# Spreading the gate rows over the partitions: from a DMA round trip through HBM to TensorE products with the identity

### Which function is being tuned?

```python
p_sh1, p_sc1, p_g1, p_sh2, p_sc2, p_g2 = adaln(c_ctx, w_ada[layer], b_ada[layer])
s_sh1, s_sc1, s_g1, s_sh2, s_sc2, s_g2 = adaln(c, w_ada[layer], b_ada[layer])
...
xp = xp + p_g1 * yp      # yp: Hyena and mLSTM (layer 0) or attention (layer 1)
xs = xs + s_g1 * ys
...
xp = xp + p_g2 * fp      # fp: dense SwiGLU (layer 0) or top-2-of-8 expert SwiGLU (layer 1)
xs = xs + s_g2 * fs
```

### What does the change do?

The round trip is taken out. VectorE writes each feature column of `modc`, repeated 128 times, into `Gb` itself (two copies of 128 x 1024 for each gate); TensorE multiplies each 128 x 128 block of it, held as weights, with the identity into four PSUM banks (16 products for each gate, 64 in all); ScalarE copies the four banks back into `Gb`. The four gates are made inside the first out projection, in the first chunk of the dense SwiGLU, in the first pair of the qkv projection, and in chunks 1 and 2 of the first expert. ScalarE's order around the first out projection is changed too.

```diff
@@ GpSimd
-            pool.wait_ge(gt_w, 16)
-            spread_gates(0)
-            pool.wait_ge(x_l, inputs_split(2))
-            spread_gates(1)
...
-            pool.wait_ge(x_l, inputs_split(3))
-            spread_gates(2)
-            pool.wait_ge(hr_mm, 4)
-            spread_gates(3)
@@ ScalarE
-            def gate_rows_out():
-                eng.wait_ge(gt_m, 1)
-                sc.copy(gate_turned, bank[3][0:64, 256:256 + P]).then_inc(gt_r, 1)
-                eng.wait_ge(gt_r, 1)
-                eng.dma_start(gate_rows.rearrange("s g (k p) -> (s g k) p", p=P), gate_turned).then_inc(gt_w, 16)
+            def gate_rows_out(s):
+                for q in range(4):
+                    eng.wait_ge(gbm, 4 * s + q + 1)
+                    sc.copy(Gb[:, q // 2, 512 * (q % 2):512 * (q % 2) + 512], bank[4 + q][:, :]).then_inc(gbt, 1)
...
-            stage_rows(2)
-            high(OUT[0])
-            high(OUT[1])
-            take_turned(1, None)
-            gate_rows_out()
-            high(OUT[2])
-            high(OUT[3])
-            high(FF0)
-            high(FF0 + 1)
             eng.wait_ge(cs_t, 3)
             eng.dma_start(o["C"][0, 0]...
             eng.dma_start(o["n"][0, 0]...
+            high(OUT[0])
+            stage_rows(2)
+            high(OUT[1])
+            take_turned(1, None)
+            high(OUT[2])
+            gate_rows_out(0)
+            high(OUT[3])
+            high(FF0)
+            high(FF0 + 1)
...
                 chunk(FFN0, c)
+                if c == 0:
+                    gate_rows_out(1)
...
                 if b == 0:
+                    gate_rows_out(2)
...
                     chunk(f, t)
+                    if r == 0 and e == 0 and c in (1, 2):
+                        for q in (2 * c - 2, 2 * c - 1):
+                            eng.wait_ge(gbm, 12 + q + 1)
+                            sc.copy(Gb[:, q // 2, 512 * (q % 2):512 * (q % 2) + 512], bank[2 + q % 2][:, :]
+                                    ).then_inc(gbt, 1)
@@ VectorE
+            def gate_source(s):
+                l, part = s // 2, 2 + 3 * (s % 2)
+                for g in range(G):
+                    ins = v_.tensor_copy(Gb[:, g, :].rearrange("p (k n) -> p k n", k=KD),
+                                         bc(modc[:, l, part, :, g], P))
+                ins.then_inc(gbs, 1)
...
-            for l in range(2):
-                for i in range(2):
-                    ins = v_.tensor_copy(gate_cols[:, 2 * l + i], modc[:, l, 2 + 3 * i].rearrange("p k g -> p g k"))
-            ins.then_inc(gt_c, 1)
+            gate_source(0)
             low(OUT[2])
             add_projection(0, 0)
...
             low(FF0 + 2)
+            gate_source(1)
             for c in range(NCH):
                 chunk(FFN0, c)
...
             low(QKV0 + 2)
+            gate_source(2)
...
                     router_gates()
+                    gate_source(3)
@@ TensorE
+            def gate_rows(s):
+                eng.wait_ge(gbs, s + 1)
+                for q in range(4):
+                    for j in range(4):
+                        c = 512 * (q % 2) + P * j
+                        ins = mm(bank[4 + q][:, P * j:P * j + P], Gb[:, q // 2, c:c + P], ident, True, True)
+                    ins.then_inc(gbm, 1)
...
                         if n == 0 and h == 0:
-                            eng.wait_ge(gt_c, 1)
-                            pe.transpose(bank[3][0:64, 256:256 + P], stage[:, 0:64], ident).then_inc(gt_m, 1)
+                            wait_inputs(1, 1)
+                            gate_rows(0)
...
                 wide(FFN0, c, 1)
+                if c == 0:
+                    wait_inputs(2, 1)
+                    gate_rows(1)
+                if c == 1:
+                    eng.wait_ge(gbt, 8)
...
                 in_pair(15 + 2 * b, QKV0 + 2 * b)
+                if b == 0:
+                    gate_rows(2)
                 if b == 1:
+                    eng.wait_ge(gbt, 12)
...
                         if e:
                             combine(n - 1, e - 1, c - 1)
+                        elif r == 0:
+                            eng.wait_ge(gbs, 4)
+                            if c == 2:
+                                eng.wait_ge(gbt, 14)
+                            for q in (2 * c - 2, 2 * c - 1):
+                                for j in range(4):
+                                    at = 512 * (q % 2) + P * j
+                                    ins = mm(bank[2 + q % 2][:, P * j:P * j + P], Gb[:, q // 2, at:at + P], ident,
+                                             True, True)
+                                ins.then_inc(gbm, 1)
```

More of the change, by code:

```diff
@@ L226, in trunk @@
         sinb = ar(0, 1024).rearrange("p (i n) -> p i n", i=8)
-        gate_cols = stage[:, 0:64].rearrange("p (s g k) -> p s g k", s=4, g=G)
-        gate_turned = stage[0:64, P:2 * P]
-        gate_rows = nc.dram_tensor("gate_rows", (4, G, D), F32, kind="Internal").ap()
         rowq = hy1[0:ROWS, :, :].rearrange("p i n -> p (i n)").rearrange("p (i n) -> p i n", i=16)
@@ L341, in trunk @@
         iz_ok = sem("hyena_gated")
[L342 to L346, removed]
+        gbs = sem("gate_broadcast_source")
+        gbm = sem("gate_broadcast_made")
+        gbt = sem("gate_broadcast_taken")
         ro_t = sem("out_projection_taken")
@@ L708, in _ @@
                          ).then_inc(ld_mg, 16)
-            def spread_gates(s):
-                for g in range(G):
-                    gp.dma_start(Gb[:, g, :], gate_rows[s, g:g + 1, :].to_broadcast([P, D])).then_inc(gb_l, 16)
-            pool.wait_ge(gt_w, 16)
-            spread_gates(0)
-            pool.wait_ge(x_l, inputs_split(2))
-            spread_gates(1)
             pool.wait_ge(resid, 2)
@@ L1230, in add_projection @@
                     low(ahead[0])
-                eng.wait_ge(gb_l, 32 * (s + 1))
+                eng.wait_ge(gbt, 4 * (s + 1))
                 for i in range(4):
@@ L1521, in _ @@
             hidden_low(FFN0, NCH - 1)
-            eng.wait_ge(gb_l, 64)
+            eng.wait_ge(gbt, 8)
             for q in range(4):
@@ L1758, in _ @@
                 experts(1)
-            eng.wait_ge(gb_l, 128)
+            eng.wait_ge(gbt, 16)
             eng.wait_ge(cb_t, 4 * NE)
@@ L2101, in ready @@
                         elif n + g == 3:
-                            eng.wait_ge(gt_r, 1)
+                            eng.wait_ge(modc_ok, 2)
                     for h in range(2):
@@ L2163, in down @@
                 ins.then_inc(used, 1)
+            eng.wait_ge(gbt, 4)
             idle_products(7, 14)
@@ L2337, in experts @@
                             eng.wait_ge(cb_t, 4 * n)
+                        if n == 0:
+                            eng.wait_ge(gbt, 16)
                         for g in range(G):
```

### What does the profiler show before the change?

One profiled execution on the slowest core, in us unless ns is written; L12 is line 12 of the kernel. 1 busy time (PEld: TensorE's weight loads), 2 busy tenths in 40 slices (PEclk: granted clock), 3 DMA queues, 4 the chain that ended last, 5 costly groups with the idle time before them and its releaser, 6 DMA issues.

```text
span 1441.6 us, 16335 instructions
## 1 busy us (share of the span) xinstructions
PE 1358.1 (94%) x6382; PEld 1055.4 (73%) x6382; DVE 1040.2 (72%) x1008; ACT 810.8 (56%) x893; POOL 29.6 (2%) x52
## 2 busy tenths in 40 slices
PE   5888899899999998999999999999999999999994
PEld 1555556578888777778888888878888888888883
DVE  0445345764454676478899898898888998988885
ACT  1343121353434555467777777767777777777671
POOL 3000000000000200000000000000000000000000
PEclk9799999999999999999999999999999999999997
DMA  9897876775555451449999999999999999999990
GB/s 329 310 329 254 296 247 221 248 205 177 196 182 180 125 183 48 141 144 360 364 362 355 332 348 363 360 343 355 342 348 363 363 347 339 348 362 364 344 334 32
DMA packets 289348, 405.17 MB, mean 281 GB/s; under 512 B 16117, under 2 KB 224272, under 8 KB 289200
## 3 DMA queue, kind: packets, MB, share of 16 engines
q1 hardware_dynamic: 282048, 391.23, 79.3%
q0 software_dynamic: 2944, 8.47, 1.9%
q10 hardware_dynamic: 4272, 4.34, 0.9%
HBM read 402.12 MB, written 1.87 MB: 280 GB/s over the span
## 4 chain that ended last, share of the span: by engine, by line
PE 80%; DVE 4%; ACT 2%; issue 1%; DVEq 0%
PE bank L1773 77%; PE bank L2140 2%; PE bank L1829 0%; ACT xn L795 0%; ACT arena L1044 0%; DVE Gb L1211 0%; ACT w_hi L499 0%; PE bank L2237 0%; PE bank L2271 0%; DVE xn L1192 0%; DVE x L1530 0%; DVE arena L1529 0%; DVE arena L1763 0%; DVE x L1764 0%; DVE w_lo L506 0%
## 5 line engine op out<-in xcount | busy, mean ns | idle before, releaser
L506 DVE TENSOR_TENSOR w_lo<-raw,w_hi 128x2048 fp32r<-128x2048 f32 (+1 forms) x238 | 543.3, 2283 | 147.0 <-ACT w_hi L499 145.2
L499 ACT CAST w_hi<-raw 128x2048 fp32r<-128x2048 f32 (+1 forms) x238 | 451.8, 1899 | 111.7 <-PE bank L1773 85.2
L1773 PE MATMUL bank<-w_hi,x_hi 128*128 128x512 f32 x1072 | 435.6, 406 | 18.1 <-issue 10.2
L1773 PE MATMUL bank<-w_lo,x_hi 128*128 128x512 f32 x1072 | 425.0, 397 | 0.0
L1773 PE MATMUL bank<-w_hi,x_lo 128*128 128x512 f32 x1072 | 421.9, 394 | 0.0
L1773 PEld LDWEIGHTS bank<-w_hi,x_hi 128*128 128x128 f32 x1072 | 203.3, 190 | 68.0 <-issue 21.2
L1773 PEld LDWEIGHTS bank<-w_hi,x_lo 128*128 128x128 f32 x1072 | 203.7, 190 | 47.0
L1773 PEld LDWEIGHTS bank<-w_lo,x_hi 128*128 128x128 f32 x1072 | 203.6, 190 | 39.1 <-issue 0.2
L506 DVE TENSOR_TENSOR w_lo<-arena,w_hi 128x2048 fp32r<-128x2048 f32 x88 | 201.7, 2292 | 36.2 <-ACT w_hi L499 36.2
L499 ACT CAST w_hi<-arena 128x2048 fp32r<-128x2048 f32 x88 | 168.0, 1909 | 28.0 <-PE bank L1773 28.0
L1773 PE MATMUL bank<-w_hi,g_hi 128*128 128x512 f32 x440 | 174.0, 395 | 1.8 <-DVE g_lo L1487 1.8
(11 more groups left out here) (281 smaller groups left out, 922.0 us busy)
## 6 DMA issues: line engine op xcount, KB each, us to landing
raw<-in_moe_w SPq DMA_DIRECT2D x352, 512.0 KB, 5.3
arena<-in_moe_w SPq DMA_DIRECT2D x176, 512.0 KB, 5.2
raw<-in_w_ada SPq DMA_DIRECT2D x96, 512.0 KB, 6.6
raw<-in_ff_w SPq DMA_DIRECT2D x66, 512.0 KB, 4.4
raw<-in_ev_w_in SPq DMA_DIRECT2D x28, 512.0 KB, 8.4
raw<-in_at_w_qkv SPq DMA_DIRECT2D x12, 512.0 KB, 4.6
raw<-in_ev_w_out SPq DMA_DIRECT2D x8, 512.0 KB, 6.0
Gb<-gate_rows POOLq DMA_DIRECT2D x8, 512.0 KB, 4.5
```

Of the source, the lines that this page charges most:

```text
L499: nc.scalar.copy(w_hi[:, t % SPL, c], place[:, c]).then_inc(hi_ok, 1)
L506: nc.vector.tensor_tensor(w_lo[:, t % SPL, c], raw_slot(n)[0][:, c], w_hi[:, t % SPL, c].bitcast(F32), ALU.subtract).then_inc(lo_ok, 1)
L1773: return pe.matmul(out, lhsT, rhs, start=start, stop=stop)
```

### What were the times without the change?

| | before |
|---|---|
| median of 3 runs | 1442.5 us (1441.89 to 1443.4) |
| profiled execution, its own time / span | 1443.4 us / 1441.6 us |
| TensorE (PE) busy | 1358.1 us (94%) |
| VectorE (DVE) busy | 1040.2 us (72%) |
| ScalarE (ACT) busy | 810.8 us (56%) |
| GpSimd (POOL) busy | 29.6 us (2%) |
| chain of work that ended last | PE 80%, DVE 4%, ACT 2% |
| DMA transfers `Gb<-gate_rows` | x8, 512 KB each, 4.5 us to landing |

### What did the forecast say?

TensorE was taken to bound most touched stages: 7.4 us of products - 1.0 hidden wait + 0.5 in qkv = about +7 us, less about 0.5 for removed work, gives +6.5 us, 1449 us, between 1444.5 and 1454.

### Faster or slower?

Run time went up by 1.2%.

The changed kernel took 1459.5 us (median of 4 runs, 1458.5 to 1460.5) against 1442.2 us: a ratio of 1.0119, 95% interval 1.0102 to 1.0137. It is 17.3 us slower, where 6.5 us was forecast. The traced execution took 1466.3 us (span 1464.5 us), so its stages add up to 22.9 us over the trace before and not to 17.3. Why this execution took 6.8 us longer than the median is not shown; the trace tells where the time went, the medians how much.

The account below looks back on a forecast made before the run.

Parts of the forecast that it names:

- TensorE bounds the stages: In most stages touched, TensorE sets the time; work added to its stream is paid in full, removed DMA work gives nothing.
- The direction: Whole kernel: slower, chance 0.78, against 0.15 for the same and 0.07 for faster.
- The broadcasts: Eight broadcasts taken out were nearly hidden; the one wait that shows is 0.65 us of VectorE at the first residual.
- the price of one product: On TensorE, 0.115 us for each 128x128 fp32 product: 7.4 us for 64, about 1.8 us for each gate.
- a possible gain: ScalarE's earlier split of the third projection tile shortens the first out projection; with products filling TensorE waits, 1441 us.
- the wait that a gate fills: The second gate hides in a 1.0 us wait for the first gated hidden block: -1.0 us.
- VectorE's two copies for a gate: Some 1.2 us each on VectorE, fitting into gaps except in the qkv stage.
- ScalarE's four: Four copies for each gate on ScalarE, 0.59 us each, fitting into gaps except in the qkv stage.
- The 0.5 us added for VectorE's work in qkv: In the qkv stage, whose end waits 2.60 us for VectorE, its copies do not fit into gaps: +0.5 us.

### Why the kernel became slower than forecast

**The cause.** The 17.3 us are two costs. The 64 products on TensorE cost 12.2 us by the stages of the trace (3.3 in the first out projection, 2.3 in the dense SwiGLU, 2.9 in qkv, 3.7 in the experts); with ScalarE's new order in both, the kernel with the products took 11.3 us more than the one with its gates through HBM (1459.5 against 1448.2 us). The state stores, issued 36 us earlier than before, cost 6 to 8 us: the new order of ScalarE alone, in the kernel before, made it 6.2 us slower; putting only the 4 KB store of `n` back in the changed kernel took 6.9 us off (1452.6 us); and with the products made as transposes, putting both stores back took 8.2 us off (1455.6 to 1447.45 us). 12.2 + 6.2 = 18.4 us, near the 17.3 us measured. The traces show the second cost apart from the spread of the times: from the issue of the out projection's weights to TensorE's first product with them it takes 24.1 to 24.7 us in the three traces with the small store early, and 16.3 us in all six with it late. Against it stand the runs with both stores put back and the products as they are: their medians fell by 2.0 and 1.7 us only (1457.5 and 1457.8 us), and not at all with ScalarE's whole order put back (1460.0 us). The last paragraph of this section tells what is known of that.

**Right: TensorE bounds the stages, and what is put into its stream is paid.** The direction held. The broadcasts had indeed been hidden: taking out the eight transfers of 512 KB gave nothing back at the first residual, where the wait for them had shown (VectorE waited 0.65 us for a broadcast before, 0.82 us for TensorE after).

**Wrong: the price of one product.** The prediction read 24 records of the attention scores in 2.92 us as 24 products and took 0.115 us for each, 7.4 us for 64. They were 12 products: the scores code issues 12 in one call, and an fp32 product leaves two records. The trace after has 128 records for the 64 products:

```profile
L1770 PE MATMUL bank<-cst,Gb x128: 270/275/275, 284.3 to 681.2; 128*128 128x128 f32 x128
```

The 16 products of a gate take 3.73 us there, 0.23 us each; 14.9 us in all, twice the term. The run that made them as transposes shows the other side: 16 records, 1.91 us. So the second record of each product cost 4 x (3.73 - 1.91) = 7.3 us, about the 7.5 us by which the term was short. Rows before could have warned of it: products of the split tiles (fp32r, 512 columns) stand 0.22 to 0.23 us apart,

```profile
390.22 0.39 PE L1773 MATMUL bank<-w_lo,x_hi 128*128 128x512 f32 x1
390.44 0.39 PE L1773 MATMUL bank<-w_hi,x_lo 128*128 128x512 f32 x1
390.67 0.39 PE L1773 MATMUL bank<-w_hi,x_hi 128*128 128x512 f32 x1
```

so an fp32 product with 128 columns costs about as much as one of these four times as wide. The Trainium skill (FP8 and Floating Point Precision, TensorE Precision Notes) counts four passes through the array for a true fp32 product. The trace agrees in time (0.23 us for 128 columns of fp32 against 0.22 to 0.23 us for 512 of fp32r), while its records number two.

**Wrong: what was left out.** The prediction named ScalarE's new order only as a possible gain (an earlier split of the third projection tile) and gave no term to the two state stores, which moved from 287.5 to 251.9 us, right ahead of the out projection's weights at 252.3 us. They cost 6 to 8 us. The store of `n` writes 1,024 elements of 4 bytes to separate places. Behind it the weights' queue fell to about 25 GB/s for 4 us, their landing rose from 6.0 to 16.5 us, and since the copy of the staged rows had been put behind the split of the first tile, TensorE waited 9.0 us for it. With the store of `n` late and the 512 KB store of `C` early the landing was 7.0 us, so the large store alone was not the cause; the small one early without it was not run. With both stores late and the staged rows still behind the split, TensorE waited only 0.7 us for them, so their place alone was not the cause either; how much of the cost would stay with the stores early and the rows ahead of the split was not run. The Trainium skill (DMA: Bandwidth & Descriptors, Specifications) asks for transfers of at least 512 bytes for line rate and says that shorter ones are done by read-modify-write. The traces agree that pieces of 4 bytes are costly (1,040 packets, 0.00 MB, and a queue that stood at 25 GB/s behind them); they do not show a read-modify-write.

**Right in kind: the wait that a gate fills, and the other engines.** The prediction took off 1.0 us because the second gate would fill TensorE's wait for the first gated hidden block of the dense SwiGLU: that wait disappeared, and the gate there cost 2.3 us where the others cost 2.9 to 3.7. VectorE's two copies for a gate took 1.29 us for both where about 1.2 us each was assumed, and ScalarE's four 0.59 us each, as assumed. The 0.5 us added for VectorE's work in qkv is not seen: qkv grew by 2.9 us, less than the products' 3.73 us, and the wait of 2.60 us that the term was read from stands 10.9 us behind the end of qkv, where TensorE turns the queries, and is 2.6 us after the change too.

**What moves the time besides.** One kernel, the changed one with both stores put back, ran between 1453.5 and 1460.8 us. Two of its traces differ by 1.6 us in the first out projection (granted clock 1.00 and 0.94) and 2.2 us in the attention (0.98 and 0.94), and agree to 0.05 us in the dense SwiGLU at 1.00. This also covers the changed kernel with ScalarE's whole order put back: 1460.0 us, no faster, though its weights landed in 6.2 us; its trace had 2.4 and 3.3 us more in the same two stages at 0.91 and 0.94. The mean granted clock of each execution fits: of the 14 executions of these two kernels, the five at 0.973 or more took 1453.5 to 1457.4 us and the nine at 0.972 or less 1458.1 to 1460.8 us, and all four with the whole order put back are among the nine. With the small store alone put back, all four executions had 0.973 or more, so a part of the 6.9 us there may be luck. That the clock hid the gain is inferred from these figures and not shown by a run of its own, and why it fell that way each time is open.

### What carries over to other kernels?

Count records against the products in the code before taking a price from a row: one fp32 product here was two records, and a transpose of the same block, with the same output, one. In a diff look first for what moved, not for what it computes: a 4 KB store of single elements ahead of weights that the next stage waits for cost at least half as much as the new arithmetic (6 to 8 against 12.2 us). Where a median will not move, compare stage by stage, and trust the stages in which the granted clock is the same.

### What did the runs show of the hardware?

- A store of 1,024 pieces of 4 bytes held the queues back long after its own packets: the weights moved at about 25 GB/s from 260 to 264 us, and landed after 16.5 us instead of 7.0 us with that store alone elsewhere. In the kernel before, with the same store at 288 us, the queues slumped too (75 GB/s from 292 to 296 us), but neither TensorE nor ScalarE waited for a transfer from there to 320 us.
- 128x128 fp32 on TensorE at a granted clock of 1.00: 0.23 us for a product (two records), 0.12 us for a transpose (1.91 us for 16, one record each).
- One program with unchanged work varied by 4 us between two traced executions (1454.46 and 1458.43 us). In the longer one the granted clock was lower in the first out projection (0.94 instead of 1.00) and in the attention (0.94 instead of 0.98): behind waits of TensorE of 2.36, 2.35 and 1.42 us it stood at 0.50, the lower of its two levels (1.2 instead of 2.4 GHz), from 269.4 to 272.0 us, and from 274.0 us to the end of that stage at 1.00.
